# x in four transfers, the first norm by half rows, and the first piece of weights split in halves between the turned tiles

**Profiler page.** The page is one execution under the profiler, slowest core; times in us unless marked ns, Lnnn a source line. Parts: engine busy times, 40 slices in busy tenths (PEclk is TensorE's granted clock), DMA queues, the critical chain, the costliest instruction groups (busy, mean ns, idle before and its releaser), DMA issues.

```text
span 1408.2 us, 21547 instructions
## 1 busy us (share of the span) xinstructions
PE 1324.5 (94%) x8862; PEld 1191.1 (85%) x8862; DVE 896.5 (64%) x1311; ACT 686.2 (49%) x999; POOL 154.1 (11%) x239
## 2 busy tenths in 40 slices
PE   5999999999998998899999799799999989899999
PEld 5987899878997887799999667699999866799998
DVE  4456378878556544555544766667777687667776
ACT  4344455534535444543333655455444675555443
POOL 7000030022000000020000213000000051000000
PEclk9999999999999999899999999999999999999999
DMA  8531355422735433366666533346666432266663
GB/s 279 180 120 63 120 181 181 151 89 93 250 122 180 179 120 106 119 180 180 181 188 187 162 108 120 90 141 188 181 180 181 150 104 75 69 201 180 181 185 99
DMA packets 207457, 212.69 MB, mean 151 GB/s; under 512 B 7425, under 2 KB 153811, under 8 KB 207360
## 3 DMA queue, kind: packets, MB, share of 16 engines
q1 hardware_dynamic: 204288, 206.25, 46.4%
q0 software_dynamic: 2480, 4.02, 0.8%
q10 hardware_dynamic: 592, 1.05, 0.2%
HBM read 210.25 MB, written 1.05 MB: 150 GB/s over the span
## 4 chain that ended last, share of the span: by engine, by line
PE 67%; DVE 6%; ACT 4%; issue 1%; POOL 0%; DVEq 0%; ACTq 0%
PE psum_a L464 8%; PE psum_a L466 8%; PE psum_a L465 8%; PE psum_b L464 8%; PE psum_b L466 8%; PE psum_b L465 8%; PE psum_c L465 4%; PE psum_c L464 4%; PE psum_c L466 4%; DVE w_lo L454 2%; PE psum_c L2369 1%; ACT w_hi L444 1%; PE psum_c L582 1%; ACT junk_rows L625 1%; PE psum_c L2339 1%
## 5 line engine op out<-in xcount | busy, mean ns | idle before, releaser
L454 DVE TENSOR_TENSOR w_lo<-raw,w_hi 128x2048 fp32r<-128x2048 f32 (+4 forms) x228 | 438.5, 1957 | 75.1 <-ACT w_hi L444 74.1
L444 ACT ACTIVATE w_hi<-raw 128x2048 fp32r<-128x2048 f32 (+4 forms) x233 | 372.7, 1633 | 27.6 <-PE psum_b L466 13.8
L464 PE MATMUL psum_a<-x_hi,w_hi 128*128 128x256 f32 x752 | 215.3, 286 | 4.7 <-DVE w_lo L454 4.7
L464 PE MATMUL psum_b<-x_hi,w_hi 128*128 128x256 f32 x752 | 214.9, 286 | 0.8 <-issue 0.8
L465 PE MATMUL psum_a<-x_lo,w_hi 128*128 128x256 f32 x752 | 214.2, 285 | 0.0
L466 PE MATMUL psum_a<-x_hi,w_lo 128*128 128x256 f32 x752 | 214.0, 285 | 0.0
L465 PE MATMUL psum_b<-x_lo,w_hi 128*128 128x256 f32 x752 | 214.0, 285 | 0.0
L466 PE MATMUL psum_b<-x_hi,w_lo 128*128 128x256 f32 x752 | 213.8, 284 | 0.0
L464 PEld LDWEIGHTS psum_a<-x_hi,w_hi 128*128 128x128 f32 x752 | 146.0, 194 | 6.5 <-DVE w_lo L454 5.1
L464 PEld LDWEIGHTS psum_b<-x_hi,w_hi 128*128 128x128 f32 x752 | 145.6, 194 | 2.3 <-issue 0.9
L465 PEld LDWEIGHTS psum_a<-x_lo,w_hi 128*128 128x128 f32 x752 | 145.7, 194 | 1.2
(11 more groups left out here) (502 smaller groups left out, 2461.3 us busy)
## 6 DMA issues: line engine op xcount, KB each, us to landing
raw<-in_ffn_w_up_dram SPq DMA_DIRECT2D x88, 512.0 KB, 5.1
raw<-in_w_in_dram SPq DMA_DIRECT2D x40, 1024.0 KB, 6.0
raw<-in_w_gu_dram SPq DMA_DIRECT2D x44, 512.0 KB, 5.2
raw<-in_ffn_w_down_dram SPq DMA_DIRECT2D x44, 512.0 KB, 3.6
raw<-in_w_down_dram SPq DMA_DIRECT2D x22, 512.0 KB, 5.8
raw<-in_w_br_ssm_dram SPq DMA_DIRECT2D x8, 1024.0 KB, 5.1
raw<-in_w_xkv_dram SPq DMA_DIRECT2D x8, 1024.0 KB, 5.6
raw<-in_w_out_dram SPq DMA_DIRECT2D x8, 1024.0 KB, 5.1
```

The costliest lines, as they stand in the source:

```text
L444: act.activation(k.w_hi[:, s, 0:size], k.raw[:, s, 0:size], ACT.Copy).then_inc(*k.rounded.at(*key))
L454: dve.tensor_tensor(k.w_lo[:, s, 0:size], k.raw[:, s, 0:size], k.w_hi[:, s, 0:size].bitcast(F32), ALU.subtract).then_inc(*k.split.at(*key))
L464: pe.matmul(out_ap, l[0], r[0], start=start, stop=False, skip_group_check=True)
```

**Old kernel.**

| what | value |
|---|---|
| time, median of 3 runs | 1410.93 us (1409.12 to 1413.58) |
| the profiled execution's own time | 1409.73 us |
| its span | 1408.2 us |
| mean granted TensorE clock | 0.978 |
| PE busy, share of the span | 1324.5 us, 94% |
| DVE, ACT, POOL busy | 64%, 49%, 11% |
| PE busy from 0 to 19 us | 4.07 us |
| PE busy from 31.60 to 88.70 us | 57.10 us |

**Computes.**

```python
def rms_norm(x, g):
    xf = x.astype(jnp.float32)
    y = xf * lax.rsqrt(jnp.mean(xf * xf, axis=-1, keepdims=True) + RMS_EPS)
    return (y * g.astype(jnp.float32)).astype(x.dtype)

h = rms_norm(x, g_pre_mix[l])                                   # x: 256 x 1024
q, k, v, z, xbc, dt_raw, ga, gs = _split(h @ w_in[l], IN_SIZES) # q: 1024 columns
...                                                             # mixers, feed-forward
```

**Modification.** x is loaded in four transfers, one for each row tile and half of its columns, each with its own semaphore. The first norm uses the helpers by half rows. The first piece of weights (four K tiles of q0) is rounded and subtracted in two halves, each behind a tile of x: on both engines ahead of tile 1 and ahead of tile 3. The second piece is split in two halves too, behind tile 7. TensorE turns tiles 0 to 3 first, and tiles 4 and 5 behind the matmuls of K tile 0, tiles 6 and 7 behind those of K tile 1.

```diff
+PARTS = [(m, c) for m in range(MT) for c in range(2)]
+HALVES = (1, 3)
...
-        self.x_in, self.first_rows, self.rows_in, self.consts_in = (new(n, 16) for n in ("x_in", "first_rows", "rows_in", "consts_in"))
+        self.x_in = {(m, c): new(f"x_in{m}{c}", 16) for m, c in PARTS}
+        self.first_rows, self.rows_in, self.consts_in = (new(n, 16) for n in ("first_rows", "rows_in", "consts_in"))
         self.gain_in, self.mem_in, self.stored = (new(n, 16) for n in ("gain_in", "mem_in", "stored"))
         self.rounded, self.split, self.used = new("rounded"), new("split"), new("used")
+        self.rounded_first, self.split_first = new("rounded_first"), new("split_first")
...
-    sp.dma_start(k.res[:, :, :], k.ins["x"][0].rearrange("(m p) d -> p m d", p=P)).then_inc(*k.x_in.at("x"))
+    for m, c in PARTS:
+        sp.dma_start(k.res[:, m, part(c)], k.ins["x"][0, m * P:(m + 1) * P, part(c)]).then_inc(*k.x_in[m, c].at("x"))
...
+def half_of(k, p, h):
+    key, parts = k.pieces[p]
+    n = parts[0][1] * parts[0][2] // 2
+    return key, parts[-1][0], p % SLOTS, slice(n * h, n * h + n)
+def act_split_half(k, h):
+    act = k.nc.scalar
+    key, last, s, at = half_of(k, k.act_split_at, h)
+    if h == 0:
+        act.wait_ge(*k.arrived[s].by(*key, last))
+    act.activation(k.w_hi[:, s, at], k.raw[:, s, at], ACT.Copy).then_inc(*(k.rounded if h else k.rounded_first).at(*key))
+    k.act_split_at += h
+def dve_split_half(k, h):
+    dve = k.nc.vector
+    key, _, s, at = half_of(k, k.dve_split_at, h)
+    dve.wait_ge(*(k.rounded if h else k.rounded_first).by(*key))
+    dve.tensor_tensor(k.w_lo[:, s, at], k.raw[:, s, at], k.w_hi[:, s, at].bitcast(F32), ALU.subtract).then_inc(
+        *(k.split if h else k.split_first).at(*key))
+    k.dve_split_at += h
...
-def pe_turned(k, unit, act_in, pieces=(0, 1), k0=0, first=True, last=True, after=None):
+def pe_turned(k, unit, act_in, pieces=(0, 1), k0=0, first=True, last=True, after=None, in_halves=False):
     pe, ps = k.nc.tensor, k.bank[unit]
     for half, j in enumerate(pieces):
-        pe.wait_ge(*k.split.by(unit, j))
+        pe.wait_ge(*(k.split_first if in_halves else k.split).by(unit, j))
         w = piece_of(k, (unit, j), 4, 512)
         for kt in range(4):
             kk = half * 4 + kt
+            if in_halves and kt == 2:
+                pe.wait_ge(*k.split.by(unit, j))
             if after:
                 pe.wait_ge(*k.lo_made.by(after, kk))
             for c in range(4):
                 mm = three(k, ps[:, c * SEQ:(c + 1) * SEQ], [x[:, kt, c * P:(c + 1) * P] for x in w],
                            [x[:, k0 + kk, :] for x in act_in], first and kk == 0 and c % 2 == 0, last and kk == 7)
+            if in_halves and kk < 2:
+                pe_turn_late(k, after, kk)
         mm.then_inc(*k.used.at(unit, j))
...
-def act_turn(k, tag, dst, gain, kd=KD, k_to=0):
+def act_turn(k, tag, dst, gain, kd=KD, k_to=0, halves=()):
     act = k.nc.scalar
     for j in range(kd):
+        if j in halves:
+            act_split_half(k, halves.index(j) % 2)
         act.wait_ge(*k.turned.by(tag, j))
         act.activation(dst[0][:, k_to + j, :], quarter(k, j), ACT.Copy,
                        scale=k.cols[:, gain + j:gain + j + 1]).then_inc(*k.hi_made.at(tag, j))
-def dve_turn(k, tag, dst, gain, kd=KD, k_to=0):
+def dve_turn(k, tag, dst, gain, kd=KD, k_to=0, halves=()):
     dve = k.nc.vector
     for j in range(kd):
+        if j in halves:
+            dve_split_half(k, halves.index(j) % 2)
         dve.wait_ge(*k.hi_made.by(tag, j))
         dve.scalar_tensor_tensor(out=dst[1][:, k_to + j, :], in0=quarter(k, j), scalar=k.cols[:, gain + j:gain + j + 1],
                                  in1=dst[0][:, k_to + j, :].bitcast(F32), op0=ALU.mult, op1=ALU.subtract).then_inc(*k.lo_made.at(tag, j))
...
-def act_norm_parts(k, tag, key):
+def act_norm_parts(k, tag, ready):
     for m, c in PARTS:
-        k.nc.scalar.wait_ge(*k.res_added.by(*key, m, c))
+        k.nc.scalar.wait_ge(*ready(m, c))
...
-def pe_turn_parts(k, tag):
+def pe_turn_parts(k, tag, whole=True):
     pe = k.nc.tensor
     pe.wait_ge(*k.scaled_dve.by(tag, 0))
     for j in range(4):
@@ -668,8 +709,15 @@
     pe.wait_ge(*k.scaled_dve.by(tag, 1))
     for j in range(4):
         pe.transpose(quarter(k, j)[:, P:2 * P], k.normed_rows[:, 1, j * P:(j + 1) * P], k.ident[:]).then_inc(*k.turned.at(tag, j))
-    pe.wait_ge(*k.scaled_act.by(tag))
-    for j in range(4, KD):
+    for kk in range(2 if whole else 0):
+        pe_turn_late(k, tag, kk)
+def pe_turn_late(k, tag, kk):
+    pe = k.nc.tensor
+    if kk == 0:
+        pe.wait_ge(*k.scaled_act.by(tag))
+    for j in (4 + 2 * kk, 5 + 2 * kk):
         pe.wait_ge(*k.lo_made.by(tag, j - 4))
         for m in range(MT):
             mm = pe.transpose(quarter(k, j)[:, m * P:(m + 1) * P], k.normed_rows[:, m, j * P:(j + 1) * P], k.ident[:])
...
-    pool_norm(k, "mix")
+    pool_norm_roots(k, "mix")
...
-    pe_turn(k, "mix")
+    pe_turn_parts(k, "mix", False)
     for unit in ("q0", "q1", "k0", "k1"):
         pe_bank(k, unit)
-        pe_turned(k, unit, k.X, after="mix" if unit == "q0" else None)
+        pe_turned(k, unit, k.X, after="mix" if unit == "q0" else None, in_halves=unit == "q0")
...
-    act.wait_ge(*k.x_in.by("x"))
-    act_norm(k, "mix", k.res)
+    act_norm_parts(k, "mix", lambda m, c: k.x_in[m, c].by("x"))
     act.wait_ge(*k.cols_in.by("first"))
-    act_norm_scale(k, "mix", k.res)
-    act_turn(k, "mix", k.X, col["g_pre_mix"])
-    act_split(k)
+    act_norm_scales(k, "mix")
+    act_turn(k, "mix", k.X, col["g_pre_mix"], halves=HALVES)
+    act_split_half(k, 0)
+    act_split_half(k, 1)
...
-    dve.wait_ge(*k.x_in.by("x"))
-    dve_norm_sums(k, "mix", k.res)
-    dve.wait_ge(*k.masks.by("ident"))
-    dve_norm_scale(k, "mix", k.res)
     dve_columns(k, "first", [(0, 8)], k.psum_b)
+    dve_norm_means(k, "mix")
+    dve_norm_scales(k, "mix")
     dve.wait_ge(*k.cols_in.by("first"))
-    dve_turn(k, "mix", k.X, col["g_pre_mix"])
-    dve_split(k)
+    dve_turn(k, "mix", k.X, col["g_pre_mix"], halves=HALVES)
+    dve_split_half(k, 0)
+    dve_split_half(k, 1)
```

More of the change, by code:

```diff
@@ L609, in dve_turn @@
                                  in1=dst[0][:, k_to + j, :].bitcast(F32), op0=ALU.mult, op1=ALU.subtract).then_inc(*k.lo_made.at(tag, j))
-PARTS = [(m, c) for m in range(MT) for c in range(2)]
 def part(c):
     return slice(512 * c, 512 * c + 512)
-def act_norm_parts(k, tag, key):
+def act_norm_parts(k, tag, ready):
     for m, c in PARTS:
-        k.nc.scalar.wait_ge(*k.res_added.by(*key, m, c))
+        k.nc.scalar.wait_ge(*ready(m, c))
         k.nc.scalar.activation(k.junk_rows[:, m, part(c)], k.res[:, m, part(c)], ACT.Square,
@@ L3449, in scalar_program @@
     act_post_parts(k, "ffn", ("ffn", "dn", FT - 1))
-    act_norm_parts(k, "fox", ("ffn",))
+    act_norm_parts(k, "fox", lambda m, c: k.res_added.by("ffn", m, c))
     for layer, (mixer, tag) in enumerate(((act_fox, "fox"), (act_mla, "mla"))):
@@ L3456, in scalar_program @@
         mixer(k)
-        act_norm_parts(k, f"ffn{layer}", ("out", layer))
+        act_norm_parts(k, f"ffn{layer}", lambda m, c: k.res_added.by("out", layer, m, c))
         act_norm_scales(k, f"ffn{layer}")
@@ L3461, in scalar_program @@
         if layer == 0:
-            act_norm_parts(k, "mla", ("ffn0",))
+            act_norm_parts(k, "mla", lambda m, c: k.res_added.by("ffn0", m, c))
     for m, c in PARTS:
```

**Outcome.** About level: a run takes 0.33% less time than it did.

| what | before | after |
|---|---|---|
| time, median of 9 runs each | 1409.65 us (1408.84 to 1413.94) | 1405.12 us (1404.02 to 1407.29) |
| ratio to before, 95% interval | | 0.9967 [0.9958, 0.9977] |
| the same on another chip, 22 and 11 runs | 1409.66 us | 1406.09 us, 0.9968 [0.9956, 0.9980] |
| the profiled execution: own time, span | 1409.73, 1408.2 us | 1407.29, 1405.6 us |

The kernel became 0.33% faster, 4.5 us.

A forecast was written before the change was run, and what follows sets the result against it. It took TensorE's wait for operands before q0 as the only limit the change touches. q0 ending near 26.1, not 32.1, gave 6 us; 1410.9 - 5.7 made 1405.2 us, 8 in 10 between 1402.5 and 1408.8.

The forecast's parts named there:

- A time of 1405.2 us, 5.7 under before: Whole kernel: 1410.9 us less 5.7 is about 1405.2 us; chance of over 0.3% faster 0.65, within 0.3% 0.31.
- the sum: Up to the end of q0: the predicted times together put that end 6 us earlier, near 26.1 instead of 32.1 us.
- The norm by half rows, with the last part of x still landing at 5.9, starts the tiles 2.1 us earlier, near 9.1: First norm: 2.1 us from last square to scale, scale ending near 8.8, first rounded tile of x near 9.1 us.
- K tile 0 is 2.7 us behind the first tile, by halving the rows of the trace: Start of q0: first half piece rounded by about 10.6 and subtracted by 11.8 us, so TensorE starts 7.1 us earlier.
- The late transposes, slow matmuls and the second piece give back, so that K tile 4 comes 8.5 us behind K tile 0: Within q0: eight late transposes (about 1.5 us), 12 or more slow matmuls, second piece's first half subtracted only near 20.3 us.
- The forecast end of q0: End of the first projection: TensorE finishes it near 26.1 us instead of 32.1.
- Nothing later is tied to absolute time: After q0, to the kernel's end: the 6 us gained at the start should reach the end.
- The way to slower, all 96 matmuls of q0 at the slow pace: In q0: transposes' interruptions hold every matmul at 0.21 us, ending it at 34.2, for 1413 us; chance of slower 0.04.

**Why the prediction came out, and which step missed.**

The main cause of the gain is that the first matmul no longer waits for a whole piece of weights behind eight tiles of x. (q0 and q1 are the first two products, K tile 0 the first twelve matmuls of q0.) Before, K tile 0 came 7.8 us behind the first rounded tile of x; changed, it comes 2.7 to 3.0 us behind. From the first rounded tile to the first matmul of q1 the changed kernel needs 17.7 and 17.8 us in two profiles where the kernel before needed 20.9: 3.1 to 3.2 us less. With the first piece whole and all else changed, that distance was 20.25 us and the ratio 0.9994 [0.9981, 1.0007]; with the interleaving kept and the old norm and single transfer put back, the time was still 0.23% under before [0.12%, 0.33%].

- *A time of 1405.2 us, 5.7 under before.* Measured 1405.12, but 4.5 us (3.2 to 5.9 by the interval) under a base whose median over nine runs is 1409.65; the first three had given 1410.93. At q1 the traces gained 4.96 and 3.27 us where the sum had 6; the prediction took off 5.7 of these and did not say why. So the agreement to 0.1 us is luck: a base 1.3 us too high and a gain 1.2 us too large cancelled.
- *The norm by half rows, with the last part of x still landing at 5.9, starts the tiles 2.1 us earlier, near 9.1.* This is the step that missed. Its first half held: from the last part's square to the scale took 2.2 us. The landing did not: it was 6.30 in one profile of the changed kernel and 7.84 in the other, which leaves 1.76 and 0.22 us of the 2.1. With the four transfers and the new norm alone the landing was 7.99 and the kernel took 0.9994 of the time before [0.9982, 1.0007].
- *K tile 0 is 2.7 us behind the first tile, by halving the rows of the trace.* Right to 0.3 us: 3.01 and 2.73. In the first of these, where x landed early, the half piece waited 0.17 us for its weights to land. The half operations cost a little more than half: 1.05 and 1.23 us, against 1.90 and 2.29 whole.
- *The late transposes, slow matmuls and the second piece give back, so that K tile 4 comes 8.5 us behind K tile 0.* Right in kind, undersized by 0.3 and 0.7 us: 21.25 behind 12.46, and 22.95 behind 13.72, with 15 and 19 matmuls at the slow pace (0.21 us each, the later ones 0.12). TensorE did wait for the second piece: 0.33 us between two starts where 0.12 is usual, in both. The forecast end of q0, 26.1, was 27.1 and 28.8.
- *Nothing later is tied to absolute time.* It held where the clock was granted alike: 3.27 us at q1 were 3.3 us at the last residual add in the second profile. In the first one the 5.7 us still there at 776 us were 2.5 at the end, with the granted clock 0.03 lower in windows of the same work at 800 to 850 and 1100 to 1150 us of the kernel before. Of seven profiles of changed kernels, the three with a mean granted clock of 0.975 lost 3.0 to 3.2 us of their lead behind the first feed-forward layer, the four at 0.977 to 0.979 at most 0.2. That the clock took it is argued from this; no run varied the clock alone.
- *The way to slower, all 96 matmuls of q0 at the slow pace.* It did not come: 12 slow ones stood ahead of the first late transposes, and behind them only two or three in the first profile and seven in the second.

What stays open: whether the new norm with its four transfers is worth anything in time over the old norm. 0.9967 and 0.9968 against 0.9977 point to about 1.4 us, but the intervals overlap, and the second profile's first rounded tile was no earlier than with the old norm (10.99 and 11.03). With x in one transfer again and the new norm kept, the ratio was 0.9978 [0.9967, 0.9990]. Why the four transfers land late is open too, and so is what halving the second piece is worth, as no kernel left out that alone.

**What to carry to other kernels.**

At a kernel's start the first matmul waits until the whole first unit of each operand is prepared (here 5.14 us of idle time for a whole piece, 2.41 and 2.13 for half of one). So cut the first unit of preparation on each helper engine, and put it between the preparations it was queued behind. Take the distance from the first prepared tile to the next unit's first matmul as the measure, since it is free of the transfer's luck and of the clock's scatter later. It is not free of the slow pace at the start, which held 13 to 24 matmuls in eight profiles, up to 1 us apart at 0.09 us each; count them. Don't take a transfer's landing time over to the same bytes in smaller transfers: take the timing of a trace that has those transfers, and of more than one execution.

**What the runs showed of the hardware that was not expected.**

**Four transfers of 256 KB were slower than one of 1 MB, with the same weights behind them.** The DMA view of the first 10 us, in slices of 0.25 us, GB/s: one transfer, then the second profile of the changed kernel.

```profile
GB/s 0 0 0 0 0 0 0 129 49 0 150 311 426 426 377 459 393 442 426 377 361 410 410 418 393 426 401 410 401 418 393 385 401 377 385 393 385 393 377 393
```

```profile
GB/s 2 0 0 0 0 0 0 139 197 352 336 328 385 344 221 254 238 180 197 279 254 213 213 262 295 287 352 320 377 377 385 377 401 393 401 393 410 401 401 401
```

With one transfer the engines reach about 400 GB/s at 3 us and stay there. With four they fall to 180 to 300 between 3.5 and 6.5 us. The Trainium skill's page "DMA: Bandwidth & Descriptors" (Rules for kernel authors) advises at least 1 MiB for each transfer for bandwidth. The trace agrees in direction, but the slow stretch also holds the 1 MB transfers of weights that follow, so the size of the parts alone is not shown to be the cause. Another part may be that SyncE took 1.78 us to issue the four transfers and 0.43 us for the one, so that the last part's issue began at 2.1 us and not at 0.8. No run separates the two.

**The slow pace at the start of q0 lasted 3.4 or 5.3 us.** The kernel that had only the new norm and its four transfers, and the kernel before, start q0 within 0.02 us of each other, behind the same 4.69 us of idle time and as many transposes, 16, though these began at 9.78 us in the first and at 10.52 in the kernel before. The windows view of TensorE (length, busy time and matmuls, granted clock, DMA share, GB/s), the first of these, then before:

```profile
18.98:24.26 5.28, 5.28 (x24) 1.00 0.64 196
24.26:32.90 8.64, 8.64 (x74) 1.00 0.90 319
```

```profile
19.00:22.36 3.36, 3.36 (x15) 1.00 0.67 159
22.36:32.07 9.71, 9.71 (x83) 1.00 0.93 329
```

At 0.21 us for 256 columns the first stretch is at the 1.2 GHz level, although the column of the granted clock reads 1.00; at 0.12 the second is at 2.4 GHz. Nine matmuls more at the slow pace cost 9 x 0.09 = 0.8 us, and that is by how much q1 came later with the new norm alone (32.90 and 32.07). The Trainium skill's page "TensorE: Matmul & The Clock Gate" (What's actually happening) says that the number of matmuls at the lower level changes from run to run of one kernel. Two profiles of the changed kernel agree with it: 15 and 19 matmuls of q0.
